# Head outputs and first-norm rows transposed by ScalarE's DMAs in place of TensorE

## What was changed

In passes 1 to 7 the transposes of the head outputs leave TensorE: after the four ON copies of a head, ScalarE issues four DMAs that transpose `onb` (128 x 512 each) into `gatedT`, and VectorE multiplies `gatedT` by the gate in place. In passes 2 to 7 the first norm's four blocks go the same way: ScalarE issues one DMA per block (128 x 1024) from `xnb` into `hT`, and VectorE conditions `hT` in place. The second norm's transposes (ET), pass 0 and the sample pass stay as they are. ScalarE waits for a head's (a block's) transposes to land before it writes `onb` (`xnb`) again.

```diff
+        def by_dma(P):
+            return P.idx in range(1, 8)
...
+        def rows_by_dma(P, which):
+            return which == 0 and P.idx in range(2, 8)
...
 # TensorE
+                elif kind == "AT" and rows_by_dma(P, 0):
+                    pass
...
-                elif kind == "OT":
+                elif kind == "OT" and not by_dma(P):
...
 # ScalarE, AN
-                    if before:
+                    if before and rows_by_dma(PROMPT[before[0] % 8], before[1]) and before[0] < 8:
+                        s.wait_ge(ht_in, ht_loads(PROMPT[before[0]], before[2]))
+                    elif before:
                         s.wait_ge(pe_done, pe.at("hT", *before))
...
+                    if rows_by_dma(P, which):
+                        s.wait_ge(act_done, act.at("xnb", p, which, a))
+                        if a == 0:
+                            s.wait_ge(pe_done, pe.at("fg", p - 2, NFF - 1))
+                        s.dma_start_transpose(out=hT[:, P.par, :, a * 128:(a + 1) * 128], in_=xnb[:, :]).then_inc(ht_in, 16)
...
 # ScalarE, ON
-                    if a:
+                    if by_dma(P) and (a or p > 1):
+                        s.wait_ge(ot_in, ot_loads(P, a - 1))
+                    elif a:
                         s.wait_ge(pe_done, pe.at("ot", p, a - 1, len(P.rb) - 1))
...
+                    if by_dma(P):
+                        for rb in range(4):
+                            s.wait_ge(act_done, act.at("onb", p, a, rb))
+                            s.dma_start_transpose(out=gatedT[:, a * 4:(a + 1) * 4, rb * 128:(rb + 1) * 128], in_=onb[:, rb, :]) \
+                                .then_inc(ot_in, 16)
...
 # VectorE, AH
+                    if rows_by_dma(P, which):
+                        v.wait_ge(ht_in, ht_loads(P, a))
+                        for c in range(8):
+                            x = hT[:, P.par, c, tok0:tok0 + nb]
+                            v.tensor_scalar(out=x, in0=x, scalar1=mA[:, 0, c, P.seq:P.seq + 1], scalar2=mA[:, 1, c, P.seq:P.seq + 1],
+                                            op0=ALU.mult, op1=ALU.add).then_inc(dve_done, dve.step(("hT", p, which, a)))
+                        continue
...
 # VectorE, OT
+                    if by_dma(P):
+                        v.wait_ge(ot_in, ot_loads(P, a))
+                        for rb in (0, 2):
+                            o = gatedT[:, a * 4:(a + 1) * 4, rb * 128:rb * 128 + 256]
+                            v.tensor_tensor(out=o, in0=o, in1=sgv(P, a)[:, :, rb * 128:rb * 128 + 256], op=ALU.mult) \
+                                .then_inc(dve_done, dve.step(("gated", p, a, rb + 1)))
+                        continue
```

More of the change, by code:

```diff
@@ L595, in emit_program @@
         ptm2_in = sem("ptm2_in")
+        ot_in, ht_in = sem("ot_in"), sem("ht_in")
         hist_out = sem("hist_out")
@@ L617, in cast_loads, with ot_loads, ht_loads @@
             return 16 * len([v for v in uses_of_slot(u) if casting(v)])
+        def by_dma(P):
+            return P.idx in range(1, 8)
+        def ot_loads(P, a):
+            return 64 * (H * (P.idx - 1) + a + 1)
+        def rows_by_dma(P, which):
+            return which == 0 and P.idx in range(2, 8)
+        def ht_loads(P, a):
+            return 16 * (4 * (P.idx - 2) + a + 1)
         last_extra = [max(u for u in range(len(USES)) if SLOT[u] == s) for s in range(NS, NS0)]
@@ L1070, in scalar_program @@
                     s.wait_ge(pool_done, pool.at("rsH", p, a))
-                    if a:
+                    if by_dma(P) and (a or p > 1):
+                        s.wait_ge(ot_in, ot_loads(P, a - 1))
+                    elif a:
                         s.wait_ge(pe_done, pe.at("ot", p, a - 1, len(P.rb) - 1))
-                    elif p and not P.smp:
+                    elif by_dma(P):
                         s.wait_ge(pe_done, pe.at("ot", p - 1, 3, 3))
```

## What the kernel has to compute

```python
x = _layer_norm(x, ln_in_g, ln_in_b)
h = x * (1.0 + sc_t) + sh_t              # first norm's rows, then conditioned
proj = h @ w_in                          # q, k, v, g, gates ...
...
o = _head_norm(o).reshape(B, L, RET_V_WIDTH)     # 4 heads x 512
y_ret = (jax.nn.silu(g) * o) @ w_o_ret
u = c_gate * x_in
y_conv = (b_gate * causal_dwconv(u)) @ w_o_conv
merged = sigmoid(gate_ret) * y_ret + sigmoid(gate_conv) * y_conv
x = _layer_norm(ALPHA * x + g_t * (merged @ w_out + b_out), ln1_g, ln1_b)
...
```

## Where the time went without the edit

| what | value |
|---|---|
| time, median of 3 runs | 3230.54 us (3186.32 to 3419.77) |
| the profiled execution | 3190.4 us, span 3188.9 us on its slowest core |
| granted TensorE clock, cores | 0.971 to 0.982 |
| PE busy | 2994.6 us, 94% |
| PEld busy | 1439.3 us, 45% |
| DVE busy | 1741.0 us, 55% |
| ACT busy | 900.1 us, 28% |
| POOL busy | 741.5 us, 23% |
| chain that ended last | PE 79%, DVE 8%, issue 4%, DMA 3%, ACT 3%, POOL 2% |
| DMA queue of SyncE (q1) | 428.16 MB, 40.0% of 16 engines |
| DMA queue of GpSimd (q0) | 86.52 MB, 17.9% |
| DMA queue of ScalarE (q10) | 0.42 MB, 0.1% |

### One profiled run, no edit

How to read it: one execution, slowest core, us unless ns; L and a number is a source line. 1 busy time by engine, 2 the same in 40 slices (tenths; PEclk the granted TensorE clock), 3 DMA queues, 4 the chain that set the end, 5 groups by cost and what they waited for, 6 DMA issues and landing times.

```text
span 3188.9 us, 51988 instructions; the slowest of 8 cores (3164.8 to 3188.9 us)
## 1 busy us (share of the span) xinstructions
PE 2994.6 (94%) x15921; PEld 1439.3 (45%) x16216; DVE 1741.0 (55%) x3464; ACT 900.1 (28%) x1532; POOL 741.5 (23%) x1072
## 2 busy tenths in 40 slices
PE   4888978799899999999999999999999999999987
PEld 2444444344354445444454445444444445444443
DVE  3455176356364665556564665556564665556365
ACT  2222133123241224312341224312341224312131
POOL 2112443411143011510133013210133011510131
PEclk9987999899999999999999999999999999999999
DMA  9997989676888354443644354443644354443533
GB/s 180 200 208 150 207 159 178 147 188 163 227 210 220 120 171 153 156 148 120 212 166 159 119 187 157 153 139 106 205 153 159 119 171 153 155 149 120 178 115 124
DMA packets 148459, 518.45 MB, mean 163 GB/s; under 512 B 18784, under 2 KB 19296, under 8 KB 147424
## 3 DMA queue, kind: packets, MB, share of 16 engines
q1 hardware_dynamic: 122736, 428.16, 40.0%
q0 software_dynamic: 23760, 86.52, 17.9%
q10 hardware_dynamic: 1696, 0.42, 0.1%
HBM read 526.64 MB, written 74.90 MB: 189 GB/s over the span
## 4 chain that ended last, share of the span: by engine, by line
PE 79%; DVE 8%; issue 4%; DMA 3%; ACT 3%; POOL 2%; SPq 0%; DVEq 0%; POOLq 0%; ACTq 0%
PE ps L949 17%; PE ps L964 9%; PE ps L894 8%; PE ps L902 7%; PE ps L917 7%; PE ps L833 6%; PE ps L810 6%; PE ps L824 6%; PE ps L910 3%; PE ps L928 3%; PE ps L860 2%; PE ps L873 1%; DVE tmp L1314 1%; DMA yp<-xa 1%; PE ps L864 1%
## 5 line engine op out<-in xcount | busy, mean ns | idle before, releaser
L949 PE MATMUL ps<-hT,ring 128*128 128x512 bf16 (+2 forms) x2890 | 564.9, 354 | 9.7 <-DVE gbuf L1147 4.1
L949 PEld LDWEIGHTS ps<-hT,ring 128*128 128x128 bf16 x2944 | 271.9, 98 | 298.6 <-issue 9.6
L1369 DVE SCALAR_TENSOR_TENSOR tmp<-ps,fwt,tmp 128x511 f32<-128x511 f32 x352 | 263.2, 748 | 219.7 <-POOL tmp L1572 167.7
L894 PE MATMUL ps<-hT,ring 128*128 128x512 bf16 (+1 forms) x1529 | 334.4, 373 | 16.7 <-ACT mergedT L1077 10.5
L964 PE MATMUL ps<-ring,gbuf 128*128 128x512 bf16 x1289 | 289.9, 382 | 6.2 <-DVE tmp L1395 2.6
L833 PE MATMUL ps<-hT,ring 128*128 128x512 bf16 (+1 forms) x1141 | 235.7, 363 | 15.4 <-DVE gbuf L1318 9.2
L894 PEld LDWEIGHTS ps<-hT,ring 128*128 128x128 bf16 x1568 | 148.4, 100 | 191.1 <-issue 37.6
L917 PE MATMUL ps<-gbuf,ring 128*128 128x512 bf16 x968 | 227.0, 384 | 6.8 <-DMA ring<-wbf 5.5
L1325 DVE TENSOR_TENSOR tmp<-tmp,ps 128x512 f32<-128x512 f32 x128 | 87.7, 686 | 261.8 <-PE ps L917 166.6
L824 PE MATMUL ps<-ring,hT 128*128 128x512 bf16 (+1 forms) x940 | 220.7, 385 | 6.4 <-DVE S_p L1284 2.0
L902 PE MATMUL ps<-hT,ring 128*128 128x512 bf16 (+1 forms) x1007 | 220.7, 372 | 5.4 <-DMA ring<-wbf 4.5
(11 more groups left out here) (204 smaller groups left out, 3856.3 us busy)
## 6 DMA issues: line engine op xcount, KB each, us to landing
ring<-wbf SPq DMA_DIRECT2D x611, 512.0 KB, 3.8
ring<-wpan POOLq DMA_DIRECT2D x109, 512.0 KB, 9.2
wbf<-ring SPq DMA_DIRECT2D x82, 512.0 KB, 7.7
xa<-xp SPq DMA_DIRECT2D x32, 512.0 KB, 6.2
xa<-wpan POOLq DMA_DIRECT2D x32, 512.0 KB, 13.7
yp<-xa SPq DMA_DIRECT2D x32, 512.0 KB, 7.0
ring<-wmod POOLq DMA_DIRECT2D x17, 512.0 KB, 16.0
wbf<-xa SPq DMA_DIRECT2D x12, 512.0 KB, 9.8
```

The costliest lines, as they stand in the source:

```text
L894: i = t.matmul(ps[:, 0:T], lhsT=wk[:, kc * 256 + off:kc * 256 + off + 128], rhs=h[:, kc, 0:T], start=kc == 0, stop=kc == 7)
L949: i = t.matmul(ps[:, t0:T], lhsT=wf[:, kc * 256 + off:kc * 256 + off + 128], rhs=h[:, kc, t0:T], start=kc == 0, stop=kc == 7)
L1369: v.scalar_tensor_tensor(out=y[:, o + 2 - k:o + L], in0=fa[:, o:o + L - 2 + k], scalar=fwt[:, f, k:k + 1], in1=y[:, o + 2 - k:o + L], op0= ...
```

## A guess before measuring

It took TensorE to bound the steady passes: 3189 us, less 44 us of transposes, plus 25 to 45 us of waits at head 3, gave 3170 to 3190 us; it predicted 3185 us, no change, range 3125 to 3300.

## Timing with the edit

New time over old: 1.0546, so slower.

The changed kernel is slower: the ratio to the kernel before is 1.0546, with a 95% interval of 1.0357 to 1.0734. Its median is 3506.14 us of four runs (3343.03 to 3762.97) against 3208.43 us before; the ratio leaves out runs in which one die's clock was disturbed, which keeps 3343.03 and 3369.86 us.

A forecast was written before the change was run, and what follows sets the result against it.

The forecast's parts named there:

- The gain: TensorE's steady passes: removing head-output transposes (7 x 4.2 us) and norm-row transposes (6 x 2.45 us) saves 44 us.
- the landing time at head 3: Head 3's product with the gate: transposes land in about 4 us; TensorE waits about 3.5 us a pass, 25 to 45 us.
- Slack for heads 0 to 2: Heads 0 to 2: their product with the gate has many microseconds of slack.
- Norm rows as fast as before: First norm's four blocks: a 4 us landing fits, and the single row buffer chains them about as fast as before.
- The strongest way to the slow side: Head 3 and norm blocks: landings of 10 us or more add 70 + 144, about 3360 us; slower by over 2%: 0.34.

## Review

### Why the prediction was wrong

I forecast no change, 3185 us, and the profiled execution took 3343 us. The main cause of the loss: head 3's transposed outputs reach the product with the gate too late for the matmuls that read them. TensorE waited 79.5 us for it in seven passes, 7.6 to 18.1 us each, where it had not waited before; and the 16 matmuls behind these waits took 41.3 us instead of 7 x 3.62 = 25.3 us, at a lower granted clock. That is 95 us of the 196 us or so that were lost (the span grew by 152.6 us, although 43.6 us of transposes were saved). With only the head outputs moved the kernel was 4.1% slower than before; with head 3 alone put back on TensorE, 1.45%.

**The gain was right.** I forecast that 44 us of transposes would leave TensorE; 43.6 us did.

**The step that failed is the landing time at head 3.** I took 4 us from weight loads of 512 KB, counted it from ScalarE's last copy, added the two products, and got a wait of 3.5 us a pass, 25 us in all, and at most 45 us if the issues held ScalarE. It was 79.5 us, with no pass below 7.6 us. A transpose of a head landed 5.9 us after its issue at the median and 16.2 us at most. In pass 4 the last copy ended at 1959.18 us, the last of four issues began at 1961.28 us behind the three before it, and its transpose landed 8.7 us later: 10.8 us from the copy, where I had counted 4. The slack that I counted from (the gate panel and 1.9 us of matmuls) was right in kind: TensorE was through with it at 1960.95 us, when the last transpose had not been issued. That the landings are late is shown; why they are is shown in part only. The DMA engines were busy all through this wait (share 1.02 from 1955 to 1972 us), but with SyncE's weight loads cut to an eighth TensorE still waited 79.8 us at head 3, and in passes 2 to 7 51.0 us instead of 61.4.

The Trainium skill, in "Advanced Engine Details and Errata", section "X-Bar Transpose (TRN2)", says that transposing DMAs are as fast as regular ones. For the time to landing of small tiles between SBUF buffers the trace does not agree: 5.9 us at the median for 128 KB, beside 3.9 us for 512 KB from memory. How a large transpose compares in bandwidth no run here shows.

**Slack for heads 0 to 2: wrong in part.** Their products had microseconds to spare, but VectorE and ScalarE work in order. VectorE, standing for a head's transposes, made the next head's masked scores late: 23.2 us of TensorE's waits, where there had been none. ScalarE, issuing, delivered the convolution's copies late, and TensorE waited 17.3 us where it had not. With three heads moved and head 3 not, these waits were still 25.8 and 16.2 us, more than the 22 us or so of transposes saved, and the kernel was 1.45% slower.

**Norm rows as fast as before: wrong.** The four blocks share a row buffer, so each copy waits for the landing before it. Landings of up to 10.4 us, in pass 3, made the last merged block late, and over all passes TensorE waited 40.6 us for it against 3.9. With the norm rows moved alone the kernel was 1.2% slower. This wait is mostly contention: with SyncE's weight loads cut to an eighth, its part in the six passes that move rows fell from 36.8 to 3.2 us, and the median landing of these transposes from 4.6 to 3.2 us.

**The clock was missing from the sum.** I priced a wait at its length. Two of the groups behind waits, the 16 matmuls of each pass after head 3 and the 64 behind the late merged block, cost 29 us more than at full clock: 16.0 us for the first, and 12.6 us for the second (96.5 us instead of 6 x 13.98 us in the six passes that move rows; 13.98 us is what the 64 took in these passes of the kernel before).

**The strongest way to the slow side** was a landing of 10 us or more, with 10 us at head 3 and 6 us at each norm block: 3360 us. The profiled execution took 3343 us, so the total was close, though the landings were mostly shorter, the norm blocks cost 37 us rather than 144, and the clock, which it left out, made up for some of that. Its mechanism, engines that wait in order for a late transfer, is what happened; I gave it too little weight against an estimate that no row of a transposing DMA stood behind.

Two rivals were tried. Issue time on ScalarE alone (112 issues of 1.2 us are close to the loss of the head part) does not hold: one DMA per head instead of four left the kernel 4.8% slower, with a median landing of 10.0 us. Contention with the weight loads explains the norm rows and, of the whole loss, about a third or somewhat more (with the loads cut so, the change costs some 103 us, beside a single run of the kernel before with the same cut, against 157 to 184 us with full loads), and little of head 3. What keeps head 3's last transpose away when the weight loads are short is open: in pass 5 an output store and two loads were issued at the same time, and the DMA engines were busy for 0.60 of the stretch. No run took these transfers away.

### What to carry to other kernels

A transpose that TensorE does in its stream costs its 0.066 us per 128 x 128 block (4.2 us for 64); the same transpose as a DMA costs a landing, which here was 2.5 to 16.2 us (128 x 512, beside the full weight loads), and everything that waits in order for it. None of the variants here gained: the best of them, norm rows alone, was 1.2% slower. The rule drawn from these losses, not tried to a gain: move one only where the reader is further away than the longest landing, counted through every engine that stands in between, and leave the last block before a deadline where it was. A wait of several microseconds on TensorE is also to be priced with the lower clock of the matmuls behind it, here 16.0 us over the seven waits at head 3.

### What the runs showed of the hardware

- A transposing DMA from SBUF to SBUF held ScalarE's queue for about 1.2 us whether it moved 128 x 512 (median 1.22 us, 9.3 us at most) or 128 x 1024 (1.23 us, 1.5 us at most). With 128 x 2048 the median was 3.08 us, from 1.33 us up.
- ScalarE's queue moved 21.41 MB in 87,968 packets, 243 bytes each on the mean, and took 4.8% of the 16 engines' time; SyncE's moved 428.16 MB in 122,736 packets for 39.5%. Per byte that is 2.4 times the engine time, in transfers that shared the engines.
- After a wait of 10.57 us TensorE's granted clock was 0.63 over the next six microseconds, between its two levels (1.2 and 2.4 GHz), and 1.00 over the six after that, at 2.4 GHz. The Trainium skill, in "TensorE: Matmul & The Clock Gate", section "What's actually happening", says that the gate goes by how busy TensorE has been recently; the trace agrees, 16 matmuls taking 6.03 us right after the wait and 3.62 us later.
